# Expert weights of a two-layer decoder: one of the two held units of the first filling asked for without waiting, the other behind the first gather, the first two refills in halves

## The chip, the cores and the metric

The kernel runs on one core of a Trainium2 chip. The metric is the device time of one execution in microseconds. A core has TensorE (PE in the profile; PEld is its weight load), VectorE (DVE), ScalarE (ACT), GpSimd (POOL) and SyncE (SP); 16 DMA engines move data between HBM and the on-chip memory. Times given as a place, such as 357.88, are microseconds from the start of the profiled span.

## The reference

Two decoder layers on 512 tokens of width 1024: layer 0 mixes tokens by differential attention, layer 1 by multi-head latent attention, and each is followed by a mixture of experts. Only the latter matters here: 4 groups of 8 experts, a token takes the top 2 of its best group.

```python
def hier_moe(h, w_group, b_group, w_router, b_router, w1, w3, w2):
    ...
    for g in range(G):
        a = jnp.einsum('nd,edf->nef', t, w1[g])
        b = jnp.einsum('nd,edf->nef', t, w3[g])
        hid = jax.nn.silu(a) * b * combine[:, g, :, None]
        out = out + jnp.einsum('nef,efd->nd', hid, w2[g])
```

Each of the 32 experts of a layer has w1 and w3 (1024 x 256) and w2 (256 x 1024), all float32: 1 MiB each, 96 MiB a layer, and all of them are read.

## The kernel before

**Work of an expert stage.** Experts are taken in 16 pairs (`PAIRS`), `n` and `n + 16` together; each expert of a pair has 64 places for tokens, 128 rows in all. For each pair GpSimd issues a gather (an indirect DMA from `xn_d`, semaphores `gath0` and `gath1` for even and odd pairs), TensorE turns the 128 rows in eight chunks (L878 for pair 0, L861 for the others), ScalarE and VectorE apply shift and scale, TensorE multiplies by w1 (`into_hidden`, L888, then semaphore `a`), by w3 (`b`), turns the hidden rows (L895) and multiplies by w2 (L903, semaphore `y`); GpSimd scatters the result to `y_d`. Tokens beyond the places go through an overflow step after the ninth pair.

**First pair.** `turn_first_pair` waits for `gath0`. It signals `xh` after four of its eight chunks, so that ScalarE and VectorE (`modulate_first_pair`) can prepare the first half, and `xgt` after all. `expert_step` for pair 0 runs the first four chunks of w1 when `xhA` and `xhD` are there, and the rest, ending in `a`, when `xA` and `xD` are. Ahead of the turn `keep_busy(3, 22)` runs products of the identity that nobody reads.

**Weights.** They come as units of 1 MiB (128 x 2048), six to a pair: 0, 1 are w1, 2, 3 w3, 4, 5 w2. Unit `u` of a layer lies in slot `slot_order[l][u % SLOTS]` of `SLOTS = 20`: 18 in `ring`, `RQK` and `AHS`, and two, slots 18 and 19, in `X`, which holds the residual stream until GpSimd has written it to `kept_d` (semaphore `kept_out`, four writes a layer). SP issues all loads in one fixed order; its DMAs run in order in one queue (q1 in the profile), the gathers and scatters in another (q0). `arrival` records for each unit the slot and the value that the slot's semaphore has when it is there, `take` and `arrived` wait for it.

**First filling.** SP issues units 0 to 17 as their slots come free from the attention (`free_at_first`). Then it waits for the first two gathers and issues units 18 and 19, for the two slots of `X` (units 0 and 1 of pair 3):

```python
                for b in range(2):
                    sp.wait_ge(sem(f"gath{b}"), 16 * (PAIRS // 2 * l + 1))
                for u in (18, 19):
                    expert_unit(l, u)
                experts(l, BANKS, (2, 3, 4, 5))
```

**Refills.** From unit 20 on a unit waits until the pair that used its slot has done that product: 20 and 21 (w3 of pair 3) for `a` of pair 0, 22 and 23 for its `b`, 24 and 25 for its `y`, and so on. A wait on SP holds up all loads behind it. At the end of a layer `last_experts` already loads the last pair's w3 and w2 in halves.

Of the kernel before, what the change touches and what calls it, by code (L numbers as in the profile page):

```python
# [34 lines left out]
C = D // P  # L35
# [15 lines left out]
PAIRS = E // 2  # L51
# [11 lines left out]
UNIT = 2048  # L63
# [4 lines left out]
BANKS = 3  # L68
SLOTS = BANKS * RING + 2
END_BANKS = (2, 3), (4, 7), (0, 1), (5, 6)  # L70
X_SLOT = BANKS * RING
ADA_SLOTS = (4, 5, 12, 13)
FIRST_UNITS = (0, 4, 1, 5, 2, 6, 3, 7)
FIRST_SLOTS = (4, 5, 12, 13, 2, 3, 4, 5)
# [130 lines left out]
def build(nc, A, out):  # L205
    stack = ExitStack()
    with stack:
# [7 lines left out]
        def sem(name):  # L215
            if name not in sems:
                sems[name] = enter(nc.semaphore("s_" + name))
            return sems[name]
# [194 lines left out]
        PB = [PP[n // 2][:, n % 2, :] for n in range(8)]  # L413
# [8 lines left out]
        for l in range(2):  # L422
            now = []
            for key, src, k, slot, free in streams[l]:
                fills[slot] += 1
                now.append((src, k, slot, holder[slot]))
                arrival[l][key] = (slot, 16 * fills[slot])
                holder[slot] = free
            plan.append(now)
            moe_holder.append(list(holder))  # L430
            unheld = [r for r in range(RING) if not holder[r] or holder[r][0] != "wo"]
            held = [r for r in range(RING) if r not in unheld]
            slot_order.append(unheld + held[:2] + [16, 17, 12, 13, 14, 15] + list(range(RING, 2 * RING)) + held[2:] + [18, 19])
            for u in range(6 * PAIRS):
                slot = slot_order[l][u % SLOTS]
                fills[slot] += 1
                arrival[l][("moe", *divmod(u, 6))] = (slot, 16 * fills[slot])
            if l == 0:
                fills[X_SLOT:] = [n + 3 for n in fills[X_SLOT:]]
            holder = [("y", PAIRS - 2)] * RING + [None] * (2 * RING)  # L440
# [20 lines left out]
        def _(sp):  # L461
# [58 lines left out]
            def experts(l, n, parts=range(6)):  # L520

                for k in parts:
                    expert_unit(l, 6 * n + k)

            def last_experts(l):

                experts(l, LAST, range(2))
                dst = stored(l, LAST)
                for first, half, k in itertools.product((2, 4), range(2), range(2)):
                    k += first  # L530
                    before, part = divmod(6 * LAST + k - SLOTS, 6)
                    sp.wait_ge(sem("aby"[part // 2]), PAIRS * l + before + 1)
                    cols = slice(half * UNIT // 2, (half + 1) * UNIT // 2)
                    sp.dma_start(dst(k)[:, cols], (w1, w3, w2)[k // 2][l][LAST + PAIRS * (k % 2)][:, cols]).then_inc(
                        s_w[arrival[l][("moe", LAST, k)][0]] if half else sem(f"part{first}"), 16)
# [5 lines left out]
            for l in range(2):  # L541
# [17 lines left out]
                else:  # L559
                    for u in (0, 1, 10, 11, 12, 13, 14, 15, 4, 5, 6, 7, 2, 3, 16, 17, 8, 9):  # L560
                        expert_unit(1, u)
                for b in range(2):
                    sp.wait_ge(sem(f"gath{b}"), 16 * (PAIRS // 2 * l + 1))
                for u in (18, 19):
                    expert_unit(l, u)
                experts(l, BANKS, (2, 3, 4, 5))
                for n in range(BANKS + 1, BETWEEN):
                    experts(l, n)
                sp.wait_ge(sem("ctl"), l + 1)
# [39 lines left out]
        def _(pe):  # L609
# [312 lines left out]
            def expert_step(l, n):  # L922
# [13 lines left out]
                if n == 0:  # L936
                    pe.wait_ge(sem("xhA"), l + 1)
                    pe.wait_ge(sem("xhD"), l + 1)
                    into_hidden(PB[2], b, w, 0, tiles, range(C // 2))
                pe.wait_ge(sem("xA"), m + 1)  # L940
                pe.wait_ge(sem("xD"), m + 1)
                into_hidden(PB[2], b, w, 0, tiles, range(0 if n else C // 2, C)).then_inc(sem("a"), 1)
# [243 lines left out]
        def _(act):  # L1186
# [302 lines left out]
            def modulate_first_pair(l):  # L1489

                for h, (turned, done) in enumerate((("xh", "xhA"), ("xgt", "xA"))):
                    act.wait_ge(sem(turned), PAIRS * l + 1 if h else l + 1)
                    if l and not h:
                        act.wait_ge(sem("b"), PAIRS - 1)
                    for c in (4 * h, 4 * h + 2):
                        last = fn(xgT[0][:, c, :], PB[4 * h][:, (c // 2 % 2) * P:(c // 2 % 2 + 1) * P], ACT.Identity,
                                  bias=MODC[:, l, 3 + V_SHIFT, c:c + 1], scale=GC[:, 2 * l + 1, c:c + 1])
                    last.then_inc(sem(done), 1)
# [88 lines left out]
        def _(dve):  # L1587
# [381 lines left out]
            def modulate_first_pair(l):  # L1969

                for h, (turned, done) in enumerate((("xh", "xhD"), ("xgt", "xD"))):
                    dve.wait_ge(sem(turned), PAIRS * l + 1 if h else l + 1)
                    if l and not h:
                        dve.wait_ge(sem("b"), PAIRS - 1)
                    for c in (4 * h + 1, 4 * h + 3):
                        last = ts(xgT[0][:, c, :], PB[4 * h + 1][:, (c // 2 % 2) * P:(c // 2 % 2 + 1) * P],
                                  GC[:, 2 * l + 1, c:c + 1], MODC[:, l, 3 + V_SHIFT, c:c + 1], ALU.mult, ALU.add)
                    last.then_inc(sem(done), 1)
# [471 lines left out]
```

## Time and profile before

| | us |
|---|---|
| median of 3 runs | 1144.45 |
| lowest, highest | 1142.14, 1145.19 |
| the profiled execution | 1145.37 |
| its span, first to last instruction | 1143.6 |
| TensorE busy | 1049.5 (92%) |
| VectorE busy | 608.2 (53%) |
| ScalarE busy | 328.1 (29%) |
| GpSimd busy | 91.9 (8%) |

The profile is of one execution. Its page gives the busy time of each engine, the same over 40 equal slices with the granted clock of TensorE and the traffic of the DMA engines, the chain of work that ended last, and the groups of instructions that cost most. The expert stage of layer 0 lies at about 357 to 583, that of layer 1 at about 894 to 1131. A DMA shows twice: when its engine issues it (SPq, POOLq), and when its data have landed. Idle time in square brackets names what ended it; "issue" stands for a wait that the profile can't assign.

### The profile page before, as it was taken

Reading aid. Unit: us, or ns where it says so; the run is one execution under the profiler, and the core shown is the slowest. Engines: PE = TensorE matmul, PEld = TensorE weight load, DVE = VectorE, ACT = ScalarE, POOL = GpSimd, SP = SyncE. Lnnn points to the kernel's source line nnn. Section 1 sums busy time; section 2 is a strip of 40 time slices with the busy share of each in tenths; the row PEclk is TensorE's granted clock in tenths of the full one; section 3 lists DMA queues with packets and bytes.
Section 4 is the critical chain, followed back from the end, with each engine's and each line's share of the span. In section 5 each row is a group of like instructions: output and inputs, shape, how many; then the busy total and the mean of one; then the engine's idle time right before and its main releaser. Section 6 shows DMA issues by size and latency. Waiting matters only on the chain.

```text
span 1143.6 us, 15372 instructions
## 1 busy us (share of the span) xinstructions
PE 1049.5 (92%) x5698; PEld 637.9 (56%) x5698; DVE 608.2 (53%) x1464; ACT 328.1 (29%) x894; POOL 91.9 (8%) x129
## 2 busy tenths in 40 slices
PE   4999999999998999897889999999999999978997
PEld 3444444655466666564556566655457765655663
DVE  6899988897646322221256577767235622212224
ACT  4321122874231111111124545666112112111110
POOL 1000000000011111111000000000000111101110
PEclk9999999999998999999999999999998999999999
DMA  9929868918468999999996200301826799999999
GB/s 368 402 76 404 330 255 336 421 56 354 167 269 350 401 418 418 418 418 419 416 386 265 111 1 28 146 13 38 337 94 267 298 412 421 419 411 406 419 416 360
DMA packets 66816, 341.45 MB, mean 299 GB/s; under 512 B 11111, under 2 KB 11367, under 8 KB 36401
## 3 DMA queue, kind: packets, MB, share of 16 engines
q1 hardware_dynamic: 49952, 297.68, 64.5%
q0 software_dynamic: 15120, 37.63, 8.5%
q10 hardware_dynamic: 1664, 5.09, 1.1%
q8 instruction: 49, 0.80, 0.3%
q14 instruction: 31, 0.25, 0.1%
HBM read 320.90 MB, written 37.24 MB: 313 GB/s over the span
## 4 chain that ended last, share of the span: by engine, by line
PE 79%; DMA 7%; DVE 5%; issue 3%; ACT 3%; SPq 2%; DVEq 0%; ACTq 0%; POOLq 0%
PE PP L888 18%; PE PP L681 12%; PE PP L796 10%; PE PP L903 9%; PE PP L703 3%; DMA AHS<-in_moe_w 3%; PE PP L1111 3%; PE PP L1071 3%; PE PP L654 2%; PE PP L861 2%; PE PP L1115 2%; PE PP L740 2%; PE PP L751 2%; PE PP L690 2%; SPq L518 2%
## 5 line engine op out<-in xcount | busy, mean ns | idle before, releaser
L681 PE MATMUL PP<-ring,AHS 128*128 128x512 f32 x320 | 139.9, 592 | 0.0
L1982 DVE TENSOR_TENSOR PS<-PS,PP 128x256 f32<-128x256 f32 x33 | 13.9, 421 | 195.7 <-PE PP L888 186.1
L796 PE MATMUL PP<-ring,AHS 128*128 128x512 f32 x256 | 111.3, 593 | 1.4 <-ACT AHS L1444 0.8
L1989 DVE SCALAR_TENSOR_TENSOR PS<-PP,small,GF 128x512 f32<-128x512 f32 x66 | 46.5, 746 | 110.2 <-PE PP L903 100.3
L681 PEld LDWEIGHTS PP<-ring,AHS 128*128 128x128 f32 x320 | 59.7, 190 | 69.8 <-issue 69.8
L888 PE MATMUL PP<-RQK,RV 128*64 128x256 f32 x640 | 75.4, 392 | 10.1 <-issue 8.0
L796 PEld LDWEIGHTS PP<-ring,AHS 128*128 128x128 f32 x256 | 48.1, 190 | 59.7 <-issue 59.7
L888 PE MATMUL PP<-ring,RV 128*64 128x256 f32 (+1 forms) x608 | 75.6, 389 | 6.2 <-issue 3.2
L1502 ACT ACTIVATE PS<-PP 128x256 f32<-128x256 f32 x33 | 12.7, 384 | 216.6 <-PE PP L888 216.6
L888 PEld LDWEIGHTS PP<-RQK,RV 128*64 128x64 f32 x640 | 56.1, 142 | 32.0 <-issue 18.6
L888 PE MATMUL PP<-AHS,RV 128*64 128x256 f32 x640 | 71.7, 379 | 0.3 <-issue 0.3
L888 PEld LDWEIGHTS PP<-ring,RV 128*64 128x64 f32 (+1 forms) x608 | 56.2, 144 | 25.4 <-issue 11.5
L888 PEld LDWEIGHTS PP<-AHS,RV 128*64 128x64 f32 x640 | 53.6, 137 | 19.2 <-issue 4.8
L1726 DVE TENSOR_REDUCE small<-PP 128x2 f32<-128x256 f32 (+3 forms) x64 | 52.5, 822 | 15.5 <-PE PP L706 15.3
L2345 POOL DMA_INDIRECT y_d<-PS,row x31 | 31.8, 1027 | 341.9 <-DVE PS L1989 317.4
L1506 ACT ACTIVATE PS<-PP 128x256 f32<-128x256 f32 x33 | 12.7, 384 | 147.4 <-PE PP L895 147.4
L1610 DVE SCALAR_TENSOR_TENSOR ring<-ring,PS 128x1024 f32<-128x1024 f32 x44 | 51.8, 1220 | 3.5 <-DMA ring<-in_ada_t 3.1
L1958 DVE TENSOR_SCALAR RV<-PP,small 128x128 f32<-128x128 f32 x124 | 42.3, 403 | 18.2 <-PE PP L861 18.2
L690 PE MATMUL PP<-ident 128*128 128x128 f32 x320 | 47.1, 311 | 2.9 <-DVE PS L1843 1.8
L1304 ACT ACTIVATE AHS<-PP,small 128x512 f32<-128x512 f32 (+3 forms) x80 | 43.9, 558 | 14.6 <-DVE small L1726 14.4
L1478 ACT ACTIVATE RV<-PP,small 128x128 f32<-128x128 f32 x124 | 46.6, 463 | 5.3 <-PE PP L861 5.3
L690 PEld LDWEIGHTS PP<-ident 128*128 128x128 f32 x320 | 44.6, 224 | 6.3 <-issue 2.9
(348 smaller groups left out, 1677.7 us busy)
## 6 DMA issues: line engine op xcount, KB each, us to landing
AHS<-in_moe_w SPq DMA_DIRECT2D x61, 1024.0 KB, 22.6
ring<-in_moe_w SPq DMA_DIRECT2D x58, 1024.0 KB, 19.6
RQK<-in_moe_w SPq DMA_DIRECT2D x52, 1024.0 KB, 20.2
ring<-in_ada_t SPq DMA_DIRECT2D x22, 1024.0 KB, 8.4
AHS<-in_ada_t SPq DMA_DIRECT2D x18, 1024.0 KB, 7.5
X<-in_moe_w SPq DMA_DIRECT2D x16, 1024.0 KB, 22.3
ring<-in_da_w_qkv SPq DMA_DIRECT2D x10, 1024.0 KB, 11.1
RQK<-in_ada_t SPq DMA_DIRECT2D x8, 1024.0 KB, 6.6
```

The costliest lines, as they stand in the source:

```text
L681: last = mm(PB[qkv_bank(n)][:, :], HT[:, c, t * P:(t + 1) * P], us[c // 4][:, (c % 4) * NH:(c % 4 + 1) * NH], start=c == 0, stop=c == C - 1)
L690: mm(PB[bank][:, 0:P], ident[:, :], ident[:, :], start=True, stop=True)
L703: mm(o[:, 0:L], mq[g // 2][0:QK, h, t * P:L], mk[g // 2][0:QK, h, 0:L], start=True, stop=False)
L796: last = mm(PB[2 * t + n][:, :], (OT, OTM)[l][:, k, t * P:(t + 1) * P], us[k // 2][:, (k % 2) * D + n * NH:(k % 2) * D + (n + 1) * NH], st ...
L888: last = mm(o[s0:s1, 0:FF], xgT[b][:, c, s0:s1], w(2 * m + e)[:, c * FF:(c + 1) * FF], start=c == 0, stop=c == C - 1)
L903: last = mm(PB[5 + m][s0:s1, :], hidT[:, c, s0:s1], w(4 + e)[:, c * D + m * NH:c * D + (m + 1) * NH], start=c == 0, stop=c == 1)
L1304: last = fn(dst[:, a, 0:L], PB[2 * pair + a][:, 0:L], ACT.Exp, bias=nmx[:, b, a:a + 1], accum_out=total)
L1478: last = fn(xgT[b][:, c, :], PB[0][:, (c // 2) * P:(c // 2 + 1) * P], ACT.Identity, bias=MODC[:, l, 3 + V_SHIFT, c:c + 1], scale=GC[:, 2 * ...
L1610: last = stt(wt, wt, 1.0, condb, ALU.mult, ALU.mult, accum_out=MODC[:, l, w, 2 * q + c:2 * q + c + 1])
L1726: red(nmx[:, b], PP[pair][:, :, 0:L], AX.X, ALU.max, negate=True).then_inc(sem("nm"), 1)
L1958: last = ts(xgT[b][:, c, :], PB[1][:, (c // 2) * P:(c // 2 + 1) * P], GC[:, 2 * l + 1, c:c + 1], MODC[:, l, 3 + V_SHIFT, c:c + 1], ALU.mul ...
L1989: last = stt(ysb[b][:, cols], PB[5 + m][:, :], weight, GF[:, cols], ALU.mult, ALU.mult)
```

## The change

Unit 18 is issued as soon as `kept_out` allows, with no wait for a gather; unit 19 waits for `gath0` alone, and nothing waits for `gath1` on SP. Units 20 and 21 (`IN_HALVES`) come in two halves of 512 KiB each. The first halves of both (columns 0 to 1023, the four chunks that the first half of the pass reads) wait for a second increment of `xh`, which TensorE now gives after the first four chunks of pair 0's w1; the second halves wait for `a` as before. As `xh` rises twice a layer, ScalarE and VectorE wait for `2 * l + 1` where they waited for `l + 1`. The slot's semaphore rises by two steps for these units.

```diff
--- before.py
+++ after.py
@@ -69,6 +69,7 @@
 SLOTS = BANKS * RING + 2
 END_BANKS = (2, 3), (4, 7), (0, 1), (5, 6)
 X_SLOT = BANKS * RING
+IN_HALVES = SLOTS, SLOTS + 1
 ADA_SLOTS = (4, 5, 12, 13)
 FIRST_UNITS = (0, 4, 1, 5, 2, 6, 3, 7)
 FIRST_SLOTS = (4, 5, 12, 13, 2, 3, 4, 5)
@@ -433,7 +434,7 @@
             slot_order.append(unheld + held[:2] + [16, 17, 12, 13, 14, 15] + list(range(RING, 2 * RING)) + held[2:] + [18, 19])
             for u in range(6 * PAIRS):
                 slot = slot_order[l][u % SLOTS]
-                fills[slot] += 1
+                fills[slot] += 2 if u in IN_HALVES else 1
                 arrival[l][("moe", *divmod(u, 6))] = (slot, 16 * fills[slot])
             if l == 0:
                 fills[X_SLOT:] = [n + 3 for n in fills[X_SLOT:]]
@@ -521,6 +522,20 @@
 
                 for k in parts:
                     expert_unit(l, 6 * n + k)
+
+            def units_in_halves(l):
+
+                for half in range(2):
+                    cols = slice(half * UNIT // 2, (half + 1) * UNIT // 2)
+                    if half:
+                        sp.wait_ge(sem("a"), PAIRS * l + 1)
+                    else:
+                        sp.wait_ge(sem("xh"), 2 * l + 2)
+                    for u in IN_HALVES:
+                        n, k = divmod(u, 6)
+                        slot = arrival[l][("moe", n, k)][0]
+                        sp.dma_start(unit(slot)[:, cols], (w1, w3, w2)[k // 2][l][n + PAIRS * (k % 2)][:, cols]).then_inc(
+                            s_w[slot], 16)
 
             def last_experts(l):
 
@@ -559,11 +574,11 @@
                 else:
                     for u in (0, 1, 10, 11, 12, 13, 14, 15, 4, 5, 6, 7, 2, 3, 16, 17, 8, 9):
                         expert_unit(1, u)
-                for b in range(2):
-                    sp.wait_ge(sem(f"gath{b}"), 16 * (PAIRS // 2 * l + 1))
-                for u in (18, 19):
-                    expert_unit(l, u)
-                experts(l, BANKS, (2, 3, 4, 5))
+                expert_unit(l, 18)
+                sp.wait_ge(sem("gath0"), 16 * (PAIRS // 2 * l + 1))
+                expert_unit(l, 19)
+                units_in_halves(l)
+                experts(l, BANKS, (4, 5))
                 for n in range(BANKS + 1, BETWEEN):
                     experts(l, n)
                 sp.wait_ge(sem("ctl"), l + 1)
@@ -936,7 +951,7 @@
                 if n == 0:
                     pe.wait_ge(sem("xhA"), l + 1)
                     pe.wait_ge(sem("xhD"), l + 1)
-                    into_hidden(PB[2], b, w, 0, tiles, range(C // 2))
+                    into_hidden(PB[2], b, w, 0, tiles, range(C // 2)).then_inc(sem("xh"), 1)
                 pe.wait_ge(sem("xA"), m + 1)
                 pe.wait_ge(sem("xD"), m + 1)
                 into_hidden(PB[2], b, w, 0, tiles, range(0 if n else C // 2, C)).then_inc(sem("a"), 1)
@@ -1489,7 +1504,7 @@
             def modulate_first_pair(l):
 
                 for h, (turned, done) in enumerate((("xh", "xhA"), ("xgt", "xA"))):
-                    act.wait_ge(sem(turned), PAIRS * l + 1 if h else l + 1)
+                    act.wait_ge(sem(turned), PAIRS * l + 1 if h else 2 * l + 1)
                     if l and not h:
                         act.wait_ge(sem("b"), PAIRS - 1)
                     for c in (4 * h, 4 * h + 2):
@@ -1969,7 +1984,7 @@
             def modulate_first_pair(l):
 
                 for h, (turned, done) in enumerate((("xh", "xhD"), ("xgt", "xD"))):
-                    dve.wait_ge(sem(turned), PAIRS * l + 1 if h else l + 1)
+                    dve.wait_ge(sem(turned), PAIRS * l + 1 if h else 2 * l + 1)
                     if l and not h:
                         dve.wait_ge(sem("b"), PAIRS - 1)
                     for c in (4 * h + 1, 4 * h + 3):
```

On SP, at the end of the first filling and the first refills of layer 0 (`in_moe_w1` to `in_moe_w3` are the weights, `X` and `ring` the slots' memory), there stood before:

```order
L518 DMA AHS<-in_moe_w3 128x2048 [waits s_lg] x2
L518 DMA X<-in_moe_w1 128x2048 [waits s_kept_out,s_gath1,s_gath0]
L518 DMA X<-in_moe_w1 128x2048 [waits s_kept_out]
L518 DMA ring<-in_moe_w3 128x2048 [waits s_a] x2
L518 DMA ring<-in_moe_w2 128x2048 [waits s_b] x2
L518 DMA AHS<-in_moe_w1 128x2048 [waits s_y] x2
L518 DMA AHS<-in_moe_w3 128x2048 [waits s_a] x2
```

and there stands now:

```order
L519 DMA AHS<-in_moe_w3 128x2048 [waits s_lg] x2
L519 DMA X<-in_moe_w1 128x2048 [waits s_kept_out]
L519 DMA X<-in_moe_w1 128x2048 [waits s_kept_out,s_gath0]
L537 DMA ring<-in_moe_w3 128x1024 [waits s_xh]
L537 DMA ring<-in_moe_w3 128x1024
L537 DMA ring<-in_moe_w3 128x1024 [waits s_a]
L537 DMA ring<-in_moe_w3 128x1024
L519 DMA ring<-in_moe_w2 128x2048 [waits s_b] x2
L519 DMA AHS<-in_moe_w1 128x2048 [waits s_y] x2
L519 DMA AHS<-in_moe_w3 128x2048 [waits s_a] x2
```

The wait for `gath1` is gone, that for `gath0` stands a unit later, and two DMAs of 128 x 2048 have become four of 128 x 1024, two of them ahead of `a`. Layer 1 has the same rows.

On TensorE, at the start of layer 0's experts (the fillers L690, the turn of the first rows, the passes of w1 and the start of w3), the rows are these before, and after the change the same ones in the same order:

```order
L690 MATMUL PP1<-ident 128x128 [waits s_idx]
L690 MATMUL PP1<-ident 128x128 x21
L878 MATMUL PP0<-ident,RV 128x128 [waits s_gath0]
L878 MATMUL PP0<-ident,RV 128x128 x3
L878 MATMUL PP2<-ident,RV 128x128 x4
L888 MATMUL PP1<-ring,RV 64x256 [waits s_xhA,s_xhD,s_w1,s_w0]
L888 MATMUL PP1<-ring,RV 64x256 x7
L888 MATMUL PP1<-ring,RV 64x256 [waits s_xD,s_xA]
L888 MATMUL PP1<-ring,RV 64x256 x7
```

What is new there is the increment of `xh` on the last product of the first L888 rows; no wait of TensorE moves.

## Rows read from the trace of the kernel before

**Rows 1.** The page: engines' busy time, and DMA share in 40 slices of 28.6 us.

```profile
PE 1049.5 (92%) x5698; PEld 637.9 (56%) x5698; DVE 608.2 (53%) x1464; ACT 328.1 (29%) x894; POOL 91.9 (8%) x129
...
DMA  9929868918468999999996200301826799999999
```

**Rows 2.** The chain of waits, 505 to 600 us: start us, us, what.

```profile
531.95 31.06 DMA AHS<-in_moe_w
```

**Rows 3.** Timeline of TensorE, 516 to 570: start us, us, line, tiles, count, [idle before].

```profile
534.79 3.67 PE L888 MATMUL PP<-X,RV 128*64 128x256 f32 x32 [1.96 <-issue]
```

**Rows 4.** Timeline of TensorE, 350 to 377: first turn, first pass of pair 0.

```profile
357.52 1.09 PE L878 MATMUL PP<-ident,RV 128*128 128x128 f32 x8 [1.73 <-DMA RV<-xn_d,idx]
359.28 8.77 PE L888 MATMUL PP<-ring,RV 128*64 128x256 f32 x64 [0.66 <-DVE RV L1976]
```

**Rows 5.** Timeline of SP, 329 to 395: DMA issues of the first layer.

```profile
357.88 0.81 SPq L518 DMA_DIRECT2D X<-in_moe_w  x2
364.63 4.26 SPq L518 DMA_DIRECT2D ring<-in_moe_w  x4
375.33 7.71 SPq L518 DMA_DIRECT2D AHS<-in_moe_w  x6
387.89 7.24 SPq L518 DMA_DIRECT2D RQK<-in_moe_w  x5
```

**Rows 6.** Windows: us, busy us (instructions) of each engine, granted clock, DMA share, GB/s.

```profile
356.00:360.00 4.00, 1.81 (x12) 1.44 (x14) 1.68 (x7) 1.77 (x5) 0.57 (x1) 0.90 0.31 79
360.00:364.00 4.00, 4.00 (x27) 2.53 (x25) 3.56 (x16) 1.02 (x1) 0.42 (x1) 0.67 1.02 427
364.00:367.00 3.00, 3.00 (x30) 2.15 (x28) 1.71 (x3) 0.39 (x1) 0.00 (x0) 1.00 0.78 238
376.50:377.00 0.50, 0.50 (x8) 0.41 (x6) 0.50 (x2) 0.00 (x0) 0.00 (x0) 1.00 0.37 66
885.50:895.50 10.00, 8.20 (x60) 7.77 (x60) 7.02 (x31) 1.02 (x3) 2.08 (x2) 0.83 0.31 81
911.50:911.75 0.25, 0.25 (x5) 0.18 (x3) 0.25 (x1) 0.00 (x0) 0.00 (x0) 1.00 0.08 33
377.50:577.00 199.50, 176.08 (x1326) 114.85 (x1322) 48.50 (x106) 31.56 (x88) 31.05 (x31) 0.99 1.01 416
```

**Rows 7.** DMA issues at 335.05, 351.52, 375.33: median us to landing.

```profile
kept_d<-X POOLq DMA_DIRECT2D x1, 512.0 KB, 13.0
...
RV<-xn_d,idx POOLq DMA_INDIRECT x1, 6.0
...
AHS<-in_moe_w SPq DMA_DIRECT2D x1, 1024.0 KB, 4.7
```

**Rows 8.** DMA queues in windows 354:357, 355:356, 382:388; q0 gathers and scatters, q1 SP.

```profile
q0 software_dynamic: 277, 0.58, 54.7%
...
q0 software_dynamic: 114, 0.31, 83.4%
...
q1 hardware_dynamic: 267, 1.92, 76.9%
q0 software_dynamic: 254, 0.56, 23.6%
```

**Rows 9.** DMA issue at 379.28: a gather within the full stream, us to landing.

```profile
RV<-xn_d,idx POOLq DMA_INDIRECT x1, 10.6
```

**Rows 10.** Timeline of TensorE, 884 to 912: the same place in the second layer.

```profile
887.19 6.81 PE L690 MATMUL PP<-ident 128*128 128x128 f32 x44 [0.55 <-DVE idx L1886]
893.84 1.04 PE L878 MATMUL PP<-ident,RV 128*128 128x128 f32 x8
895.54 7.13 PE L888 MATMUL PP<-ring,RV 128*64 128x256 f32 x64 [0.66 <-DVE RV L1976]
```

**Rows 11.** DMA issues at 871.50 and 887.95, second layer: us to landing.

```profile
kept_d<-X POOLq DMA_DIRECT2D x1, 512.0 KB, 11.0
...
RV<-xn_d,idx POOLq DMA_INDIRECT x1, 4.2
```

## Prediction

> **What bounds the kernel now.** First the page: TensorE is busy for 92% of the span, and the DMA row stands at 8 and 9 tenths from slice 12 to 20 and again over the last ten slices [rows 1]. Those two stretches are the expert stages of the two layers. The share of busy time doesn't say which of the two sets the end there, so the chain of waits is read next: in the first layer it leaves TensorE and goes through one weight transfer of 31.06 us that landed at 563.0 [rows 2]. The timeline of TensorE shows the same from the other side: it stands still for 1.96 us before a pass of a late pair [rows 3], and from 377.5 to 577 it is busy for 176.08 of 199.5 us [rows 6]. A pair is 6 MiB, 15.0 us at the 416 GB/s that the stretch from 377.5 to 577 reaches [rows 6], while TensorE moves on by a pair in 12.56 us, the step between the releases at 375.33 and 387.89 [rows 5]. So the end of the first expert stage is set by the DMA stream, and that of the second by TensorE with the stream a step behind.
>
> Does the stream have idle time ahead of it that could be filled? Yes: the mean busy share is 0.31 over 356 to 360 and 0.78 over 364 to 367, that is 4 x 0.69 + 3 x 0.22 = 3.4 us, and 0.31 over 885.5 to 895.5, 6.9 us [rows 6]. But when a hole is filled, one has to ask what the units behind it wait for. SP issues the two held units at 357.88, the first four refills at 364.63 to 368.9, and the next unit only at 375.33, when pair 0's last product releases its slot [rows 5]. That unit landed 4.7 us after its issue [rows 7], 2.5 of which are its own data at 416 GB/s: no queue stood ahead of it. The window 376.5 to 377 shows the stream dry, at a share of 0.37 and 66 GB/s, and the second layer has the same hole at 911.5, share 0.08 [rows 6]. **The stream has thus already caught up with TensorE when pair 0 ends.** Whatever is loaded earlier before that point makes this hole wider; from there on everything starts at the release, and the release moves only with TensorE.
>
> **The change part by part.**
>
> *The first held unit without the gathers.* It now waits for `kept_out` alone. The last of these writes landed 13.0 us after an issue at 335.05, at 348.0 [rows 7]. The weights already queued ran until about 356, where the busy share falls [rows 6], so the new unit stands in the queue in time and the weights run on for another 1 MiB: 2.5 us alone. The first gather is issued at 351.52 and landed after 6.0 us, at 357.5 [rows 7], and its landing ended 1.73 us of idle time on TensorE [rows 4]. Now weights lie beside it for longer. How much it suffers is bounded by two rows of queues: alone, the gathers' queue passed 114 packets in 1 us; beside a full weight stream, 254 packets and 0.56 MB in 6 us against 1.92 MB of weights [rows 8]. So beside it a MiB of weights takes 1.05 / 0.32 = 3.3 us, and the gathers run at 42 packets per us instead of 114. The first gather is half of the 277 packets seen between 354 and 357 [rows 8], 139: at 42 per us they take 3.3 us, where they took about 1.4. The gather lands **1.9 us later**, at 359.4. The bounds are 0 (the 16 engines still serve it first) and the 10.6 us of a gather in the full stream [rows 9], which is 4.6 us later.
>
> The Trainium skill has another price for this ("DMA: Bandwidth & Descriptors", section on the anatomy of one DMA, SWDGE path): a fixed 2.0 us plus the bytes at 436 GB/s, with no term for what else is queued. As an estimate from that page a gather of 0.29 MB takes 2.7 us beside weights or not, and the delay would be 0. The traces speak against it, with 6.0 and 10.6 us beside weights, and 4.2 us in the second layer, where the queue was empty.
>
> *What the delay does on TensorE.* The turn of the first rows (L878, 1.09 us) and the passes of w1 and w3 behind it (L888) start later. The granted clock is 0.90 over 356 to 360 and 0.67 over 360 to 364 [rows 6]: at its lower level (1.2 of 2.4 GHz) for 0.8 and 2.6 us, 3.4 in all from 359.2 on, after TensorE had stood still; the two passes that take 7.13 us in the second layer took 8.77 us here [rows 4, 10], 1.64 us more. With the passes starting 2.3 us later (1.9, and 0.4 because the turn itself falls under the low clock), less of them lies under the same low stretch: 1.64 x 2.3 / 3.4 = 1.1 us come back. Bounds: nothing comes back, or the low stretch is longer by as much again, another 1.64 us. Sum for TensorE at the end of pair 0: 1.9 + 0.4 - 1.1 = **+1.2 us**.
>
> *The second held unit behind the first gather instead of both.* In the first layer the two landed 0.3 us apart; it is issued at 359.5 instead of 357.9, and the stream is dry for 1 to 2 us before it. In the second layer it goes out near 892.2 instead of 894.05. Either way it isn't needed before pair 3, over 35 us on, and costs nothing while the release of pair 0 sets the stream.
>
> *The first two refills in halves.* Two issues more per layer on SP, at about 0.4 us each. SP waits for `xh` with the `a`, `b` and `y` refills behind it, and all of those wait for events of TensorE that come later, so nothing is pushed back. The first halves start one half pass earlier (1.8 us at full clock, a quarter of 7.13, up to 3.6 at half). The bytes are the same. Priced at nothing: the cover is the hole at 376.5, which grows. The second increment of `xh` rides on a matmul that is there anyway, and the new thresholds of ScalarE and VectorE are passed by the same event as before.
>
> *The second layer.* The last kept write landed 11.0 us after 871.5, at 882.5, so the moved unit fills 2.5 us of the hole from 885.5, ahead of the gather issued at 887.95, which takes 4.2 us and lands at 892.2 [rows 11]. TensorE isn't waiting for it: it fills time with 44 products until 893.84 and turns the rows then [rows 10]. Cover for a delay: 1.6 us, and hardly any is expected. Pair 0 starts and ends when it did, the hole at 911.5 grows, and the layer is worth 0.
>
> **Sum.** First layer +1.2 us: the release at 375.33 moves to 376.5, the dry hole before it widens, and as the stream then sets the end of the stage without a break, the stage and all behind it move by the same 1.2. Second layer 0. The profiled execution took 1145.37 us (span 1143.6), so it would be 1146.6; against the median of the runs, 1144.45 (1142.14 to 1145.19), **1145.7 us**. About 0.3% (3.4 us) is what a measurement of this kernel can tell from no change.
>
> **The rivals.**
>
> *The gather isn't slowed.* The weights' backlog already lay beside it until 355.9 and both gathers landed right behind it. If the engines keep serving it, TensorE starts as before and the result is 1144.4: the release still decides. For it: 6.0 us is only 1.8 over the free 4.2. Against it: 10.6 us in the full stream. It ends in the same class as the forecast. It is also what the page's formula gives.
>
> *The gather takes the time of the full stream (slower).* One mechanism: the first gather at 351.52 beside weights until 358.5, lands after 10.6 us. Then +4.6, +0.6 for the turn at the low clock, and the clock pays back nothing: 1149.6. It decides from a landing at about 361.5 on. Against it: the weights beside it end near 358.5, while those at 379 run on.
>
> *The filled holes count (faster).* If the dry half microsecond at 376.5 isn't the weights' queue running out, the stream is worth what is moved into the holes: 2.5 us for the unit in the first layer, where the stream sets the end, and up to 2.5 in the second, where the last loads of `y` queue behind weights. That is 1142 to 1139.5. At most all 3.4 of the first layer and some of the 6.9 of the second. Against it: a landing 4.7 us after issue.
>
> *The change doesn't do what it says:* `kept_out` lands too late. At 348.0 against a queue that lasts to 356 this has 8 us to spare; 1144.4 if so.
>
> **How the numbers follow.** Forecast, +0.3 to +3: 0.50. Gather not slowed: 0.22, with 0.03 for no effect. Full-stream gather: 0.13. Holes count: 0.12. The first three lie within 3.4 us, so within 0.3% has 0.75, faster 0.12, slower 0.13. The range goes down to the near end of the faster rival, 1142.0, and up to 1149.0, just short of the far bound of the gather and the clock; what lies outside is about half of each outer case and some spread of the runs.
>
> **What would show it.** In the profile after, in the first layer: the first gather lands near 359.4 (issue to landing 7 to 9 us instead of 6.0), L878 starts there, the L888 row behind it near 361.6 and lasts about 7.7 us; the unit behind pair 0's last product is issued near 376.5, lands again after less than 5 us, and the dry hole in front of it is 1.5 us or more; the last weights of the layer land about 1.2 us later than before. In the second layer L878 stays 6.65 us behind the start of the 44 filler products. The forecast is wrong if the unit after pair 0 lands late, with weights queued ahead of it (then the holes count), or if the gather's landing doesn't move, or moves beyond 361.5.

## The result, and the profile after

The changed kernel took 1146.75 us in the median of 9 runs (1144.47 to 1148.55), the kernel before in the same comparison 1142.04 (1140.91 to 1145.19, 9 runs). The ratio is 1.0041, with an interval of 1.003 to 1.0051: **slower by 4.7 us**, 3.4 to 5.8. The forecast was +1.2 us, inside 0.3%; the time lies in the range given, and the change is above what was called no change. The profiled execution after took 1147.58 us (span 1145.8). That of before took 1145.37 and so was 3.3 us above the median that its kernel reached here.

The page after; below, TensorE's timeline over 345 to 378, with the columns of [rows 4]:

```profile
PE 1048.1 (91%) x5698; PEld 637.2 (56%) x5698; DVE 608.5 (53%) x1464; ACT 328.1 (29%) x894; POOL 92.0 (8%) x129
...
DMA  9929868909468999999996200300826899999998
```

```profile
348.60 6.81 PE L705 MATMUL PP<-ident 128*128 128x128 f32 x44 [0.56 <-DVE idx L1901]
358.20 1.10 PE L893 MATMUL PP<-ident,RV 128*128 128x128 f32 x8 [2.79 <-DMA RV<-xn_d,idx]
359.96 8.81 PE L903 MATMUL PP<-ring,RV 128*64 128x256 f32 x64 [0.66 <-DVE RV L1991]
```

After, the timelines of GpSimd (the first gather) and of SP:

```profile
349.51 1.10 POOL L2346 DMA_INDIRECT RV<-xn_d,idx  x1 [14.51 <-DVE idx L1901]
```

```profile
346.83 11.68 SPq L519 DMA_DIRECT2D X<-in_moe_w  x2
363.48 2.67 SPq L537 DMA_DIRECT2D ring<-in_moe_w  x4
368.80 0.80 SPq L519 DMA_DIRECT2D ring<-in_moe_w  x2
376.05 7.72 SPq L519 DMA_DIRECT2D AHS<-in_moe_w  x6
```

The DMA issues of 349 to 351 after, us from issue to landing:

```profile
RV<-xn_d,idx POOLq DMA_INDIRECT x2, 8.6
```

The change does what it says: unit 18 goes out at 346.83, unit 19 behind the gather, the four halves from 363.48 on. The first gather takes 8.6 us instead of 6.0 [rows 7], TensorE stands still for 2.79 us ahead of the turn instead of 1.73 [rows 4], and the pass behind it is as long as before, 8.81 against 8.77 us.

The two profiles must not be laid over each other by their clocks alone. Before, the gather was issued at 351.52, after at 349.51, and what lies between isn't the change: over 338 to 346, ahead of the first DMA that the change moves (346.83), TensorE's granted clock was 0.57 before and 0.79 after. Windows before, then after, columns as in [rows 6]:

```profile
338.00:346.00 8.00, 7.13 (x40) 6.98 (x39) 5.22 (x28) 0.64 (x2) 0.00 (x0) 0.57 1.01 410
```

```profile
338.00:346.00 8.00, 7.12 (x52) 6.80 (x51) 6.64 (x33) 0.34 (x1) 0.00 (x0) 0.79 1.02 423
```

So the stretches are counted from that issue. The release of pair 0's w2 slots, the issue of SP in the 376.05 row, comes 26.54 us behind it after and 23.81 before (375.33 - 351.52, [rows 5]).

The windows after, columns as in [rows 6]:

```profile
356.00:358.00 2.00, 0.00 (x0) 0.00 (x0) 0.00 (x0) 0.00 (x0) 0.00 (x0) 1.00 0.57 221
360.00:364.00 4.00, 4.00 (x22) 2.93 (x24) 3.59 (x18) 1.69 (x3) 0.99 (x1) 0.57 0.69 280
369.00:371.00 2.00, 2.00 (x21) 2.00 (x20) 0.46 (x3) 0.00 (x0) 0.00 (x0) 1.00 1.07 332
377.20:377.70 0.50, 0.50 (x8) 0.41 (x6) 0.50 (x2) 0.00 (x0) 0.00 (x0) 1.00 0.69 180
377.50:577.00 199.50, 176.24 (x1331) 115.19 (x1327) 48.41 (x105) 30.81 (x86) 31.11 (x31) 0.99 1.01 415
```

While the halves are moved, over 369 to 371, the DMA engines are fully busy and bring 332 GB/s. The dry half microsecond before lay over 376.5 to 377, 1.2 to 1.7 us behind the release, with 66 GB/s [rows 6]. The same stretch behind the release after is 377.2 to 377.7, with 180 GB/s. The hole of 1.5 us or more that was expected there isn't to be seen. From 377.5 on the rate is as before, 415 and 416 GB/s.

The second layer after: the timeline of TensorE, and the gather issued at 888.92:

```profile
888.16 6.81 PE L705 MATMUL PP<-ident 128*128 128x128 f32 x44 [0.56 <-DVE idx L1901]
894.81 1.04 PE L893 MATMUL PP<-ident,RV 128*128 128x128 f32 x8
896.51 7.13 PE L903 MATMUL PP<-ring,RV 128*64 128x256 f32 x64 [0.66 <-DVE RV L1991]
```

```profile
RV<-xn_d,idx POOLq DMA_INDIRECT x1, 4.5
```

The turn is 6.65 us behind the start of the fillers, as before (893.84 - 887.19, [rows 10]).

### The profile page after: what moved, and what is told of

The parts are those of the page before. It is cut to its first block, busy times and chain, and to the rows that moved or that the text cites. A ratio compares the mean times of both kernels' runs of the same rounds, so it can differ in the third digit from the quotient of the medians.

```text
span 1145.8 us, 15376 instructions
## 1 busy us (share of the span) xinstructions
PE 1048.1 (91%) x5698; PEld 637.2 (56%) x5698; DVE 608.5 (53%) x1464; ACT 328.1 (29%) x894; POOL 92.0 (8%) x129
## 4 chain that ended last, share of the span: by engine, by line
PE 80%; DMA 7%; DVE 5%; issue 3%; ACT 3%; SPq 1%; DVEq 0%; ACTq 0%; POOLq 0%
PE PP L903 18%; PE PP L696 12%; PE PP L811 10%; PE PP L918 9%; PE PP L718 3%; DMA ring<-in_moe_w 3%; PE PP L1126 3%; PE PP L1086 2%; PE PP L876 2%; PE PP L669 2%; PE PP L705 2%; PE PP L1130 2%; PE PP L755 2%; PE PP L766 2%; DMA AHS<-y_d 2%
## 5 line engine op out<-in xcount | busy, mean ns | idle before, releaser
L1517 ACT ACTIVATE PS<-PP 128x256 f32<-128x256 f32 x33 | 12.7, 384 | 218.6 <-PE PP L903 146.6
L1521 ACT ACTIVATE PS<-PP 128x256 f32<-128x256 f32 x33 | 12.7, 384 | 147.1 <-PE PP L910 147.1
```

## The experiments

The theories were: **A**, the unit beside the first gather delays it, and with it everything behind; **B**, the halves and the second increment of `xh` cost something; **C**, the second layer loses; **D**, half units are slow when asked of an empty queue, by their size or (D') by being asked for early; **E**, the low clock that follows the idle time is a cost of its own. Two measures are used: the time, and in the profile the release behind the gather's issue, as above. A third is worked out from the DMA packets in the trace: how long after pair 0's first w2 product the weights' queue has moved 100 MB. It says how far the stream is behind TensorE at the release.

**e1: the early unit alone.** The kernel before, with

```diff
+                expert_unit(l, 18)
                 for b in range(2):
                     sp.wait_ge(sem(f"gath{b}"), 16 * (PAIRS // 2 * l + 1))
-                for u in (18, 19):
-                    expert_unit(l, u)
+                expert_unit(l, 19)
```

> Only the first held unit moves: it is issued without a gather, the second still waits for both gathers, and there are no halves. Theory A (the early unit lies beside the first gather, the gather lands 2.7 us later in the first layer and TensorE starts later by as much, which is the whole loss but for noise): the first gather takes 8 to 9 us from issue to landing and the time is 2 to 4 us over the kernel before, like the changed kernel. Theory B (the halves or the second rise of xh cost): within 1.5 us of the kernel before.

1145.2 against 1141.99 us, ratio 1.0029 (1.0017 to 1.004): +3.2 us. The gather takes 8.3 us, the release comes 26.79 us behind its issue. Timeline of TensorE in e1:

```profile
358.16 1.97 PE L878 MATMUL PP<-ident,RV 128*128 128x128 f32 x8 [4.04 <-DMA RV<-xn_d,idx]
360.38 8.98 PE L888 MATMUL PP<-ring,RV 128*64 128x256 f32 x64 [0.25 <-DVE RV L1976]
```

One unit asked for early carries most of the loss. Here even the turn falls under the low clock, 1.97 us for 1.09.

**e2: the halves alone.** The changed kernel with the old hold:

```diff
-                expert_unit(l, 18)
-                sp.wait_ge(sem("gath0"), 16 * (PAIRS // 2 * l + 1))
-                expert_unit(l, 19)
+                for b in range(2):
+                    sp.wait_ge(sem(f"gath{b}"), 16 * (PAIRS // 2 * l + 1))
+                for u in (18, 19):
+                    expert_unit(l, u)
```

> Only the halves: both held units wait for both gathers as before, units 20 and 21 come in halves with the second rise of xh. Theory A: within 1.5 us of the kernel before, the first gather takes 6 us, and pair 0 ends as before. Theory B: 2 us or more slower than before.

1143.44, ratio 1.0014 (1.0001 to 1.0027): +1.6 us. The gather takes 6.7 us, the release 22.89.

**e3: the old hold in the first layer only.** The changed kernel, with

```diff
-                expert_unit(l, 18)
-                sp.wait_ge(sem("gath0"), 16 * (PAIRS // 2 * l + 1))
+                if l:
+                    expert_unit(l, 18)
+                for b in range(2 - l):
+                    sp.wait_ge(sem(f"gath{b}"), 16 * (PAIRS // 2 * l + 1))
+                if not l:
+                    expert_unit(l, 18)
```

> The changed kernel, with the waits for both gathers put back in the first layer alone; the second layer and the halves stay changed. Theory A: within 1.5 us of the kernel before, since the second layer starts behind filler products and gains and loses nothing. Theory C (the second layer loses as well, by some other wait): 1.5 to 3 us slower than before.

1143.44, 1.0017 (1.0003 to 1.003). Putting back the hold of one layer takes back as much as putting back both: the loss by the hold is in the first layer.

**e4: no wait for a gather at all.** The changed kernel, with

```diff
-                sp.wait_ge(sem("gath0"), 16 * (PAIRS // 2 * l + 1))
```

> The changed kernel with both held units issued without a gather: twice the weights beside the first gather. Theory A: the first gather of the first layer takes 10 to 11 us, pair 0 starts 4 to 5 us later than before, and the time is 5 to 7 us over the kernel before; in the second layer the gather lands up to 2 us later, which the filler products cover to within 0.5 us. Theory B: the same time as the changed kernel.

1149.66, 1.0056 (1.0036 to 1.0076). The expected 10 to 11 us of the first gather didn't come: 8.6 us, as with one unit, and a release 26.93 us behind it, as with one unit. What is new is in the second layer: there the gather takes 7.0 us, the fillers no longer cover it, and the pass starts under the low clock. From the gather's issue to pair 0's w2 product it is 20.74 us there, where it was 18.41 before. Timeline of TensorE in e4:

```profile
360.06 1.97 PE L892 MATMUL PP<-ident,RV 128*128 128x128 f32 x8 [4.40 <-DMA RV<-xn_d,idx]
...
897.47 1.38 PE L892 MATMUL PP<-ident,RV 128*128 128x128 f32 x8 [2.61 <-DMA RV<-xn_d,idx]
899.22 8.25 PE L902 MATMUL PP<-ring,RV 128*64 128x256 f32 x64 [0.37 <-DVE RV L1990]
```

**e5: the kernel before once more.** 

> The kernel before once more, unchanged: what the comparison calls a difference where there is none, and a second profile of it. The profile shown ran 3.3 us over the median of its kernel, and every experiment so far was 1 to 2 us ahead of it before the first gather. Every theory: ratio 1.000 within 0.1%, the first gather issued near 350, 6 to 7 us to its landing, span near 1140.5.

1142.32 against 1142.22, ratio 1.0000 (0.9983 to 1.0016). What the other experiments give can be read to about 0.15%, 1.7 us. Its profile is close to the one of before: gather issued at 351.61, 6.1 us, release 23.89 behind it.

**e6: halves, all asked for at `a`.** e2, and in `units_in_halves`

```diff
-                    if half:
+                    if not half:
                         sp.wait_ge(sem("a"), PAIRS * l + 1)
-                    else:
-                        sp.wait_ge(sem("xh"), 2 * l + 2)
```

> Both held units wait for both gathers, units 20 and 21 come in halves, but all four halves wait for `a` as the whole units did before; xh rises twice as in the changed kernel. Theory D (half units asked of an empty queue move at 250 to 300 GB/s in place of 416, so the stream is late at the release of pair 0): 1 to 2.5 us slower than before, and the stream isn't dry at that release. Theory D' (the early request, not the size, costs): within 0.5 us of the kernel before.

1143.26, 1.0016 (1.0002 to 1.0031), the same as e2. It isn't the early request that costs.

**e7: the second layer alone.** The kernel before, with

```diff
+                if l:
+                    expert_unit(l, 18)
                 for b in range(2):
                     sp.wait_ge(sem(f"gath{b}"), 16 * (PAIRS // 2 * l + 1))
-                for u in (18, 19):
+                for u in (19,) if l else (18, 19):
```

> The kernel before, with the first held unit issued early in the second layer alone, no halves. Theory A and the release as the bound: the gather takes 4.2 to 4.6 us, the fillers cover it, the stream is dry for longer before the release of pair 0, and the time is within 1 us of the kernel before. If filled holes counted after all: 1 to 2.5 us faster.

1143.63, 1.0009 (0.9994 to 1.0023): no change that can be told, and at most 0.7 us faster. The turn stays 6.64 us behind the fillers' start. C falls, and so does, for this layer, the rival that a filled hole is worth its 2.5 us.

**e8: one unit more held.** The kernel before, with unit 9 of layer 0 behind both gathers:

```diff
-                    for u in (14, 15, 2, 3, 6, 7, 16, 17, 8, 9):
+                    for u in (14, 15, 2, 3, 6, 7, 16, 17, 8):
...
-                for u in (18, 19):
+                for u in (18, 19) if l else (9, 18, 19):
```

> The kernel before with one unit more behind the gathers in the first layer: unit 9 waits for both too, so less weight lies beside them. Theory A: the first gather takes 4.2 to 5 us instead of 6, TensorE starts pair 0 about 1 us earlier (no more, since its fillers end then), the stream is no longer dry at the release of pair 0, and the time is 0 to 1.5 us under the kernel before. If the gather's time doesn't follow what lies beside it: 6 us as before, and the time 0 to 2 us slower.

1140.7, 0.9985 (0.9971 to 0.9999). The opposite dose has the opposite sign, though the effect is small. Timeline of TensorE in e8:

```profile
354.40 1.09 PE L878 MATMUL PP<-ident,RV 128*128 128x128 f32 x8 [0.35 <-DMA RV<-xn_d,idx]
356.15 7.13 PE L888 MATMUL PP<-ring,RV 128*64 128x256 f32 x64 [0.66 <-DVE RV L1976]
```

The turn starts 4.62 us behind the gather's issue, near the 4.2 of the empty queue [rows 11], TensorE stands still for 0.35 us ahead of it, the pass takes 7.13 us, and the release comes 20.78 us behind the issue, 2.8 us less than with the old hold. Most of that doesn't reach the stream, which is a unit short: it is now 23.1 us behind TensorE by the third measure, for 20.8 before, and no longer dry at the release. By that 0.5 us would be won, and 1.7 were measured (0.1 to 3.3): the interval barely clears zero, and the size isn't explained.

**e9: the changed kernel with more fillers in layer 0.** This is for E.

```diff
-                keep_busy(3, 22)
+                keep_busy(3, 22 if l else 34)
```

> The changed kernel with 34 instead of 22 filler products behind the routing of the first layer (2.8 us more at full clock), so that TensorE doesn't stand still while the slowed gather lands. Theory E (part of the loss is the clock, which falls after TensorE has waited for the gather and lies over pair 0's first passes): the passes of w1 and w3 take 7.1 to 7.9 us instead of 8.8, and the time is 1 to 2 us under the changed kernel, 2.5 to 4 over the kernel before. Theory A alone (only the landing counts): within 0.7 us of the changed kernel.

1146.98, 1.0047 (1.0031 to 1.0062), for 1.0041 of the changed kernel: nothing came back that can be told. Yet the clock did. (The profile counts each filler product twice: x44 for 22, x68 for 34.) Timeline of TensorE in e9:

```profile
348.50 9.49 PE L705 MATMUL PP<-ident 128*128 128x128 f32 x68 [0.56 <-DVE idx L1901]
357.89 1.09 PE L893 MATMUL PP<-ident,RV 128*128 128x128 f32 x8
359.65 7.13 PE L903 MATMUL PP<-ring,RV 128*64 128x256 f32 x64 [0.66 <-DVE RV L1991]
```

The pass takes 7.13 us, and the release is 24.65 us behind the gather's issue instead of 26.54. What was won is lost in the second layer, behind the overflow step. The same pass of w1, timelines of TensorE before, in e10 (below) and in e9:

```profile
1030.86 4.89 PE L888 MATMUL PP<-RQK,RV 128*64 128x256 f32 x27 [2.12 <-DVE PS L1989]
1037.10 0.86 PE L888 MATMUL PP<-RQK,RV 128*64 128x256 f32 x5 [1.35 <-issue]
```

```profile
1030.10 2.56 PE L888 MATMUL PP<-RQK,RV 128*64 128x256 f32 x13 [2.11 <-DVE PS L1989]
1036.33 4.10 PE L888 MATMUL PP<-RQK,RV 128*64 128x256 f32 x18 [3.67 <-issue]
```

```profile
1028.51 0.62 PE L903 MATMUL PP<-RQK,RV 128*64 128x256 f32 x3 [2.11 <-DVE PS L2004]
1034.69 5.69 PE L903 MATMUL PP<-RQK,RV 128*64 128x256 f32 x29 [5.57 <-issue]
```

TensorE stops in the middle of the pass, where no semaphore is waited for: behind 27 products before, behind 13 with 14 more of the fillers' records, behind 3 with 24 more. It is the same place counted in instructions. It goes on 6.2 us behind the start of the pass in all three, so what it has left to do ahead of that place sets how long it stands: 1.35, 3.67, 5.57 us. The DMA packets of the trace have a 16 KB transfer of the kind "instruction" there, started at 1034.70, 1033.90 and 1032.35, and TensorE goes on 1.4 to 1.5 us after it has landed. That this transfer is what it waits for is read from this coincidence, which holds in all three. The length of the stop varies with the execution too: it is 0.52 us in e5, the kernel before once more, at the same place, and again 1.45 us behind the landing. The queues over 1032.2 to 1033.4 of e9:

```profile
q1 hardware_dynamic: 66, 0.47, 94.9%
q8 instruction: 1, 0.02, 5.0%
```

So the fillers cost 4.0 us there (5.57 against 1.61 in the profile after), more than the 1.9 they won. The run doesn't say what the low clock is worth; it says that this remedy can't be judged by its own place alone.

**e10: the kernel before with more fillers in layer 0.**

```diff
-                keep_busy(3, 22)
+                keep_busy(3, 22 if l else 29)
```

> The kernel before with 29 instead of 22 fillers in the first layer (1.65 us more). Theory E: the first passes run at full clock in more executions; but the stream, not the release, then sets the first layer, so of 1.6 us at most 0.7 remain: 0 to 1 us faster, 1 us slower where the fillers outlast the gather.

1143.68, 1.0015 (1.0002 to 1.0028). The pass takes 7.13 us as well, and 2.3 us are lost at the place above. The expected gain didn't come, for the same reason.

**e11: three units held, fewer fillers in layer 1.** An attempt at a faster version: units 9, 18 and 19 of layer 0 behind the first gather alone; in layer 1 unit 18 early, 19 behind the first gather, and fewer fillers. To the kernel before and the shorter first filling of e8:

```diff
-                for b in range(2):
-                    sp.wait_ge(sem(f"gath{b}"), 16 * (PAIRS // 2 * l + 1))
-                for u in (18, 19):
+                if l:
+                    expert_unit(l, 18)
+                sp.wait_ge(sem("gath0"), 16 * (PAIRS // 2 * l + 1))
+                for u in (19,) if l else (9, 18, 19):
...
-                keep_busy(3, 22)
+                keep_busy(3, 16 if l else 22)
```

> The opposite of the change in the first layer: unit 9 is held as well, and 9, 18 and 19 wait for the first gather alone; no halves; in the second layer unit 18 early, 19 behind the first gather, and 16 fillers instead of 22 ahead of the turn. Theory A: the first gather of the first layer takes 4.5 to 5 us, the stream leads to the end of that layer and starts 0.5 us earlier than with both gathers; the second layer's turn starts 1 to 1.6 us earlier. Together 2 to 4 us under the kernel before. If the fillers' clock matters more in the second layer: its first passes at the low clock, and 0 to 2 us under.

1140.56, 0.9995 (0.9983 to 1.0006): the same as before. The 2 to 4 us that were expected didn't come.

**e12: e7 with fewer fillers in layer 1.**

```diff
-                keep_busy(3, 22)
+                keep_busy(3, 16 if l else 22)
```

> The kernel before, with unit 18 early in the second layer alone and 16 fillers instead of 22 there. The fillers are what pair 0 waits for in the second layer, so the turn starts 1 to 1.6 us earlier, right behind the gather, and with unit 18 early the stream can follow: 0.7 to 1.6 us faster than before. If the stream can't follow the release: 0 to 0.4 us.

1142.73, 0.9999 (0.9984 to 1.0015). The turn comes 4.68 us behind the gather's issue instead of 5.88, and nothing of the 1.2 us is seen in the time. In its profile they are lost again behind pair 0: from pair 0's w2 product in this layer to the end it takes 238.45 us, for 237.16 to 237.22 in before, e5 and e7. Of this 0.9 us is the overflow step's pass of w1, which lies under the low clock for longer, 9.75 us for 8.83 before. Timeline of TensorE in e12:

```profile
1012.29 9.75 PE L890 MATMUL PP<-ring,RV 128*128 128x256 f32 x32 [1.69 <-ACT RV L1480]
```

That is one execution, 1.7 us above its kernel's median; whether the others lose the time there isn't known. No version was clearly better than the kernel before; e8 is the nearest.

Put together, the release behind the gather's issue, in the profiles:

| | us |
|---|---|
| one more unit held (e8) | 20.78 |
| hold as before, at most 22 fillers (before, e2, e3, e5, e6, e7, e12) | 22.89 to 24.13, mean 23.6 |
| a unit early (after, e1, e4) | 26.54 to 26.93, mean 26.8 |

(e9, e10 and e11 mix both, with 24.65, 23.40 and 21.84.) The seven profiles of the second row hold gathers issued at both places. Those at the place of the changed kernel's, e2, e3 and e6, which also have its halves, give 22.89, 24.13 and 22.97, a mean of 23.3, and the difference from its 26.54 is again 3.2.

The stream's 100 MB come 20.8 to 20.9 us behind pair 0's w2 product in before, e1, e5, e7, e10 and e12. With the halves they come 21.0 to 21.2 behind it where a unit is early (after, e4, e9) and 21.4 to 21.8 with the old hold (e2, e3, e6). In the second layer, at 217 MB, it is 11.5 to 11.7 us in the kernels without halves and 11.7 to 12.7 in those with them. From 100 to 168 MB, the rest of the first layer, the stream takes 178.1 to 178.3 us in every one of the fourteen profiles.

## Why the time lay in the range and the sum fell short, step by step

**Luck in the number.** The time lay in the range, but the change was four times the one forecast, +4.7 for +1.2 us. It was outside the band that had 0.50 (+0.3 to +3) and outside the 3.4 us that had 0.75 together. The forecast was added to a median of three runs, 1144.45; the same kernel's median of nine was 1142.04. From there the forecast would have been 1143.2 and the upper end of the range 1146.6, just under the 1146.75 measured. The size is near the +5.2 of the rival with the full-stream gather, and its mechanism, 10.6 us to the landing, didn't occur.

**Right: what bounds the first layer.** The stream, tied to pair 0's progress, sets the end. The 178.2 us from 100 MB on are the same whatever was done ahead, and in e1 and e7, with an early unit but no halves, the stream is no less behind TensorE than before. Filling its holes bought nothing, and a release moved by 3.2 us moved the time by 3.2 (e1). (The weights alone move 68 MB in these 178.2 us, 382 GB/s; the prediction's 416 GB/s count the gathers and scatters too, so a pair takes 16.5 us instead of 15.0, which makes its point stronger. And of the last ten slices in [rows 1] the first two read 6 and 7, not 8 and 9.)

**Wrong: where the hole grows.** The dry stretch behind the release was to become 1.5 us or more. It didn't, not even in e1, where no halves are in the way: there are 66 GB/s at the same distance behind the release, as before. What grew lies ahead of the first refills, which wait for pair 0's `a` and so were delayed with it: over 364 to 367 the share was 0.78 before [rows 6] and 0.32 in e1. Windows of e1:

```profile
364.00:367.00 3.00, 3.00 (x30) 2.08 (x28) 2.79 (x7) 0.39 (x1) 0.00 (x0) 0.97 0.32 70
377.80:378.30 0.50, 0.50 (x8) 0.41 (x6) 0.50 (x2) 0.00 (x0) 0.00 (x0) 1.00 0.45 66
```

So the stream depends on pair 0 from `a` on, not only from the release. For the time this makes no difference; for the halves it took away their cover, see below.

**Right in kind: the gather is slowed.** It was to be slowed by the unit beside it, 6.0 to 7.9 us. It took 8.6, and 8.3 in e1, against 6.7 and 6.8 with the old hold where the gather is issued at the same place (e2, e3, e6). So 1.5 to 1.9 us like for like, for the 1.9 predicted. Against the profile that the prediction was worked out from it is 2.7, 0.8 more. (The 1.4 us that the prediction takes off for the undisturbed gather stands in no row; 139 packets at 114 per us are 1.2, which would give 2.1.) The rival that it isn't slowed falls. With it goes the estimate from the Trainium skill ("DMA: Bandwidth & Descriptors", section on the anatomy of one DMA, SWDGE path), 2.7 us for a gather of this size with or without weights beside it: 4.2 us in an empty queue [rows 11], 6.7 and 8.6 beside weights were measured. The full stream's 10.6 us weren't reached even with two units early (e4).

**Wrong: the clock gives 1.1 us back.** This step failed. The pass was to shrink from 8.77 to 7.7 us, because it would start later under a low stretch that stays where it is. It took 8.81 (and 8.98 in e1). The low clock came later with it: TensorE stood still for 2.79 us, and over 360 to 364 the granted clock was 0.57, where it had been 0.67 [rows 6]. The 0.4 us for the turn under the low clock didn't come either, 1.10 us for 1.09; they did in e1. So against the profile before the terms were +2.7, 0 and 0 in place of +1.9, +0.4 and -1.1, and the release moved by 2.7 (26.54 - 23.81) instead of 1.2.

The idle time and the low clock aren't two things at fixed places. In the eight profiles in which TensorE stood still for 1.50 us or more ahead of the turn, the pass took 8.27 to 8.98 us; in the six with 0.92 or less it took 7.13. With the old hold and the changed kernel's place of the gather's issue both kinds occur. In e2 and e6 the pass isn't slowed at all, in e3 it is. Timelines of TensorE in e2 and in e3:

```profile
348.98 7.63 PE L706 MATMUL PP<-ident 128*128 128x128 f32 x44 [0.56 <-DVE idx L1902]
356.61 1.09 PE L894 MATMUL PP<-ident,RV 128*128 128x128 f32 x8
```

```profile
348.73 5.18 PE L709 MATMUL PP<-ident 128*128 128x128 f32 x44 [0.56 <-DVE idx L1905]
356.47 1.35 PE L897 MATMUL PP<-ident,RV 128*128 128x128 f32 x8 [2.56 <-DMA RV<-xn_d,idx]
358.23 8.27 PE L907 MATMUL PP<-ring,RV 128*64 128x256 f32 x64 [0.41 <-DVE RV L1995]
```

In e2 the low clock lies under the fillers, 7.63 us for the 5.18 of e3 or the 6.81 of the changed kernel; nobody waits for them, as they end when the gather has landed. From the first product of w1 to pair 0's w2 it takes 10.7 us in e2 and e6, 11.9 in e3, a mean of 11.1, and 12.4 after. The changed kernel's 3.2 us over these three are thus 1.9 of the gather and 1.3 of the clock. The profile of before showed an execution with the low clock over the pass, and the prediction took that as what the kernel always does. What such an execution costs is already in the profile before, so the change didn't seem to add it. That e1's time also rose by 3.2 us fits; how often each kind of execution occurs wasn't counted, as only profiled ones show it.

**Wrong: the halves priced at nothing.** "The bytes are the same" was right, and "the cover is the hole at 376.5, which grows" wasn't. Three kernels that share the halves and the old hold in layer 0 read 1.0014, 1.0016 and 1.0017, each with an interval just above 1: about 1.7 us, 0.1 to 3.5. (e2 and e3 were compared with the same runs of before, so these are not three independent readings.) The 512 KiB pieces were asked of an empty queue and moved 332 GB/s over 369 to 371, with engines fully busy (a share of 1.07, in the windows after). Before, whole units moved at 434 there:

```profile
369.00:371.00 2.00, 2.00 (x19) 1.84 (x18) 0.88 (x7) 0.00 (x0) 0.00 (x0) 1.00 1.03 434
```

In the middle of a full stream, where this kernel already loads halves, they move far better (1109 to 1113 before):

```profile
1109.00:1113.00 4.00, 4.00 (x26) 2.06 (x24) 1.00 (x2) 0.45 (x2) 0.00 (x0) 1.00 1.01 402
```

By the third measure the stream is 0.1 to 1.0 us further behind TensorE. That is where some of the 1.7 us may go, and it doesn't settle it. The largest of these lags are with the old hold and an early gather, and no profile without halves has that pair to compare with. Counted from the gather's issue, the 100 MB come after 40.7 to 42.0 us in e2, e3 and e6, a mean of 41.2, and after 40.9 on average in before, e5, e7 and e12: only 0.3 us later. Where the rest of the 1.7 us is lost, if it is as much, stays open. So does why half units run slowly at this place and not at 1109; e6 shows only that asking for them later doesn't help.

**Right: the second layer is worth 0** for the held unit (e7). What the halves do there alone wasn't tried.

The sum as it should have been: 3.2 for the hold and 1.7 for the halves, 4.9 us; 4.7 was measured. Both terms have intervals of 1 us and more, so that they add up is no proof of either.

## What to carry to other kernels

A bulk load asked for beside a small transfer that an idle engine waits for can be paid in full, as here; a hole in the load stream is worth nothing where the loads behind it wait for that same engine. Before a profile's slow pass is used in a sum, look whether it is slow in every execution, and treat the idle time and the clock behind it as one term. When instructions are added or taken away anywhere on an engine, look further down for an "issue" gap inside a pass: it may have moved.

## What the runs showed of the hardware

- TensorE stopped inside a pass, at a place fixed in instructions, for 1.35 (before), 3.67 (e10) and 5.57 us (e9), and went on 1.4 to 1.5 us behind the landing of a 16 KB "instruction" transfer. The place moved by as many products, 14 and 24, as were added some 680 us earlier.
- The first gather's time goes in steps by what is beside it: 4.2 to 4.4 us with little or nothing (before in the second layer, e11), 5.7 to 6.8 with the tail of the first filling, 8.3 to 8.6 with one unit more, and no more with two (e4).
- 512 KiB loads asked of an empty queue moved 332 GB/s with all engines busy (after, 369 to 371), and 402 GB/s later in a full one (before, 1109 to 1113).
- Seven profiles issue the first gather at 349.4 to 349.9 us and seven at 351.1 to 351.6. Over 338 to 346 the granted clock was 0.79 or, in e2, 1.00 in the former and 0.57 to 0.59 in the latter. Both kinds occur with halves and without; the two profiles of the kernel before are both of the late kind.
